# The next pair's receptance projection issued ahead of the inverse's level 16, with narrower Gram, sample and table waits

**Profile.** How to read it: one execution, slowest core, us unless ns; L and a number is a source line. 1 busy time by engine, 2 the same in 40 slices (tenths; PEclk the granted TensorE clock), 3 DMA queues, 4 the chain that set the end, 5 groups by cost and what they waited for, 6 DMA issues and landing times.

```text
span 1181.2 us, 27213 instructions; the slowest of 8 cores (1168.7 to 1181.2 us)
## 1 busy us (share of the span) xinstructions
PE 1044.0 (88%) x12400; PEld 913.6 (77%) x12400; DVE 467.8 (40%) x1044; ACT 324.0 (27%) x552; POOL 141.7 (12%) x84
## 2 busy tenths in 40 slices
PE   5699999999797898988998999989989947899996
PEld 3589696969677868878788688678787746799996
DVE  1631506060435455545454554544554542110001
ACT  4342414141343043232441430432323300210000
POOL 0000000000220122022121201210220200000000
PEclk9699898989899899999899998899899966788988
DMA  8140303030122013021111120230220172589451
GB/s 242 35 127 22 100 2 120 1 103 1 52 56 42 20 58 59 3 77 42 55 28 38 57 44 21 57 60 3 71 47 2 25 224 81 161 242 299 164 172 43
DMA packets 73619, 90.22 MB, mean 76 GB/s; under 512 B 54160, under 2 KB 56416, under 8 KB 71328
## 3 DMA queue, kind: packets, MB, share of 16 engines
q1 hardware_dynamic: 72416, 85.84, 25.8%
q0 software_dynamic: 1088, 2.64, 0.8%
HBM read 80.06 MB, written 8.40 MB: 75 GB/s over the span
## 4 chain that ended last, share of the span: by engine, by line
PE 74%; DVE 10%; ACT 6%; issue 6%; DMA 2%; SPq 1%; DVEq 0%; ACTq 0%
PE bank L569 72%; ACT phase L1021 3%; ACT L1017 1%; DVE phase L1429 1%; PE bank L831 1%; DVE x_low L1318 1%; DVE phase L1321 1%; ACT wv_high L1028 1%; DMA gram_relay<-phase 1%; DMA phase<-in_w_glo 1%; DMA phase<-gram_relay 1%; SPq L401 1%; DVE phase L1449 1%; PE bank L808 1%; DVE phase L1428 0%
## 5 line engine op out<-in xcount | busy, mean ns | idle before, releaser
L569 PE MATMUL bank<-phase 64*64 64x64 f32 (+3 forms) x4504 | 227.0, 237 | 44.7 <-DVE phase L1449 15.0
L569 PEld LDWEIGHTS bank<-phase 64*64 64x64 f32 (+3 forms) x4504 | 181.1, 143 | 102.1 <-issue 55.6
L569 PE MATMUL bank<-phase,kept 64*64 64x64 f32 (+2 forms) x2368 | 223.4, 272 | 13.8 <-ACT phase L1021 10.6
L569 PEld LDWEIGHTS bank<-phase,kept 64*64 64x64 f32 (+1 forms) x2368 | 192.6, 176 | 24.5 <-DMA kept<-in_consts 6.5
L569 PE MATMUL bank<-kept 128*128 128x129 f32 (+5 forms) x816 | 160.9, 333 | 13.0 <-ACT phase L1021 6.8
L569 PEld LDWEIGHTS bank<-kept 128*128 128x128 f32 (+3 forms) x816 | 109.7, 191 | 52.6 <-issue 26.4
L569 PE MATMUL bank<-kept,phase 64*64 64x64 f32 (+2 forms) x2072 | 101.0, 243 | 33.0 <-issue 32.6
L569 PE MATMUL bank<-x_high,wk_high 128*128 128x342 f32 x312 | 109.8, 352 | 19.4 <-DVE x_low L1318 16.7
L569 PEld LDWEIGHTS bank<-kept,phase 64*64 64x64 f32 (+2 forms) x2072 | 93.1, 157 | 37.7 <-issue 36.1
L1021 ACT ACTIVATE phase<-bank,kept 128x342 f32<-128x342 f32 (+2 forms) x120 | 63.2, 537 | 184.6 <-PE bank L569 183.1
L569 PE MATMUL bank<-x_low,wk_high 128*128 128x342 f32 x312 | 103.0, 330 | 0.0
(11 more groups left out here) (150 smaller groups left out, 1225.4 us busy)
## 6 DMA issues: line engine op xcount, KB each, us to landing
kept<-in_w_gu SPq DMA_DIRECT2D x44, 512.0 KB, 20.3
kept<-in_w_pair SPq DMA_DIRECT2D x32, 512.0 KB, 6.3
kept<-in_w_d SPq DMA_DIRECT2D x8, 1408.0 KB, 9.8
kept<-in_w_gla SPq DMA_DIRECT2D x8, 1024.0 KB, 6.7
phase<-in_xT SPq DMA_DIRECT2D x8, 513.0 KB, 10.4
kept<-in_w_gla SPq DMA_DIRECT2D x8, 512.0 KB, 7.2
gram_relay<-phase SPq DMA_DIRECT2D x16, 256.0 KB, 3.9
kept<-in_w_o SPq DMA_DIRECT2D x8, 512.0 KB, 10.3
```

The source lines that it names most:

```text
L569: return nc.tensor.matmul(out, lhsT, rhs, start=start, stop=stop)
```

**Old kernel.**

| | before |
|---|---|
| time, median of 3 (lowest to highest) | 1176.22 us (1172.89 to 1177.21) |
| the profiled execution: its own time, its span | 1183.18 us, 1181.2 us |
| PE busy | 1044.0 us (88%) |
| DVE busy | 467.8 us (40%) |
| ACT busy | 324.0 us (27%) |
| POOL busy | 141.7 us (12%) |
| share of PE in the chain that ended last | 74% |
| mean granted clock of the eight cores | 0.894 to 0.905 |

**Task.**

```python
r, k, v, w_lo, a_lo = split_cols(token_shift(xn @ w_in, prev @ w_in, mu), SHIFT_SIZES)
decay = exp(-exp(-softplus(-(w0 + tanh(w_lo) @ w2)) - 0.5))
a  = sigmoid(a0 + a_lo @ a2)
kk = normalise_per_head(k * k_k)
k  = k * (1 + (a - 1) * k_a)
# per head, 16 heads of 64, tokens in order:
#   S_t = S_(t-1) (diag(w_t) - kk_t^T (a_t * kk_t)) + v_t^T k_t ;  o_t = S_t r_t
out = groupnorm(o) * g + b + sum(r * k * r_k) * v
merged = sigmoid(gate_a) * out + sigmoid(gate_b) * gla_out
```

**Change tried.** The eight receptance matmuls of the next pair go from the first slots to the second phase of the pair before, right ahead of the wait for the dense inverse; their two evacuations (ACT, DVE) follow, and bank 6 is waited for ahead of level 16's second set of products. With them gone from the slots, the other jobs are spread anew over the same 32 slots. The Gram products wait for the last state update and the first half of AR instead of the whole previous output; DVE masks the Gram products before it adds the state part. The three sample operations on DVE move from slot 7 to slots 5, 7 and 9. ScalarE's load of the Ln/Exp table moves from behind A to right before the Ln.

```diff
--- before.py
+++ after.py
@@ -118,11 +118,11 @@
 LOW_RANK = [(job, b, 0, 1) for job in "WA" for b in FULL]
 OWN_R = [("R", 6, kt, KT) for kt in range(KT)]
 PRODUCTS = [("K", b, kt, KT) for b in FULL for kt in range(KT)] + \
-           OWN_R[0:2] + [x for pair in zip(LOW_RANK, OWN_R[2:]) for x in pair] + [("N", b, 0, 1) for b in FULL] + \
+           OWN_R + LOW_RANK + [("N", b, 0, 1) for b in FULL] + \
            [("V", b, kt, KT) for b in FULL for kt in range(KT)]
 COST = {"W": 4 * 342, "A": 4 * 342, "N": 4 * 342, "K": 3 * 342, "V": 3 * 342, "R": 4 * RC}
 TAIL = KT
-HEAD = 3 * KT
+HEAD = 4 * KT
 SPREAD = len(PRODUCTS) - TAIL
 
 KEYS_FIRST = (16, 17)
@@ -708,7 +708,7 @@
                 if job == "R" and kt == 0:
                     pe.wait_ge(pw["R"], i * 16 + 16)
                     if i:
-                        taken_after(i - 1, "M1")
+                        pe.wait_ge(solved_ready, i * 2)
                 if job == "N" and b == 0:
                     pe.wait_ge(ksq, i + 1)
                 if job in "KV":
@@ -744,8 +744,6 @@
                     q = c - C0
                     if q == 0:
                         taken_after(i, "own")
-                        if i + 1 < NP:
-                            pe.wait_ge(r_ready, i + 2)
                     for e, r in enumerate(HALVES):
                         th, m = token_place(c, e)
                         out = bank[OUT_BANK[q]][r, 0:CR]
@@ -762,7 +760,7 @@
                     taken_after(i, "own")
                     mm(bank[7][:, 0:HD], KKB, SW[:, i, :], True, True)
                     mm(bank[7][:, HD:2 * HD], BONES, VD, True, True).then_inc(smp_bc, 1)
-                if s == 11:
+                if s == 13:
                     pe.wait_ge(smp_new, i + 1)
                     for r in HALVES:
                         last = mm(bank[7][r, 2 * HD:2 * HD + 1], SW[r, i, :], SV[r, Q_R:Q_R + 1], True, True)
@@ -776,9 +774,9 @@
                 for m in range(3):
                     projection(i, SPREAD + m)
                 pe.wait_ge(be_ready, i + 1)
+                pe.wait_ge(ar_ready, i * 2 + 1)
                 if i:
-                    pe.wait_ge(o_ready, i)
-                pe.wait_ge(ar_ready, i * 2 + 2)
+                    pe.wait_ge(s_ready, i * (NC + 1))
 
                 def gram(banks, lhs):
                     last = [None, None]
@@ -803,6 +801,8 @@
                 def queries_turned(hf):
                     if hf:
                         pe.wait_ge(gram_ready, i * 2 + 1)
+                    elif i:
+                        pe.wait_ge(o_ready, i)
                     for c in range(0, 8, 2):
                         cc = 8 * hf + c
                         last = nc.tensor.transpose(bank[QUERIES_BANK[hf]][:, c * CR:(c + 2) * CR],
@@ -811,6 +811,7 @@
 
                 def own_grams():
                     pe.wait_ge(tr_ready, i * 4 + 3)
+                    pe.wait_ge(ar_ready, i * 2 + 2)
                     for g, src in enumerate((BE, KE)):
                         for q in range(OC):
                             cc = C0 + q
@@ -881,6 +882,7 @@
                 pe.wait_ge(rkr, i + 1)
                 head_sums(("bonus", i), RK, 2)
                 keys(KEYS_FIRST)
+                keys(range(3 * KT, 4 * KT))
 
                 pe.wait_ge(own_taken, i + 1)
                 pe.wait_ge(x_dense, i + 1)
@@ -900,6 +902,8 @@
                     if lv == 0:
                         pe.wait_ge(solved_ready, i * 2 + 2)
                         pe.wait_ge(y_dense, i + 1)
+                        if i + 1 < NP:
+                            pe.wait_ge(r_ready, i + 2)
                     for hf in range(2):
                         pe.wait_ge(inv_c, i * 4 + 2 * lv + hf + 1)
                         if lv == 0:
@@ -1133,7 +1137,14 @@
                     act.wait_ge(out_of[2], JOB[2, ("K", i)])
                 f(T0[:, 1 + c0:1 + c0 + n], bank[b][:, 0:n], ACT.Copy, scale=PAR[:, i, mu:mu + 1]).then_inc(mu_ready, 1)
 
+            def receptance_mix(i):
+                act.wait_ge(r_done, i + 1)
+                f(T0R, bank[6][:, 0:RC], ACT.Copy, scale=PAR[:, i, P_MUR:P_MUR + 1]).then_inc(mu_ready, 1)
+
             def first_phase(i, s):
+                if s == 0 and i == 0:
+                    receptance_mix(0)
+
                 def tanh(dst, job, b, bias):
                     c0, n = TB[b]
                     act.wait_ge(done[b], JOB[b, (job, i)])
@@ -1147,16 +1158,12 @@
                         tanh(LD, "W", b, P_HW0)
                     if s == ENDS["A", b] + 1:
                         tanh(A, "A", b, P_HA0)
-                    if b == 2 and s == ENDS["R", 6] + 1:
-                        act.wait_ge(r_done, i + 1)
-                        f(T0R, bank[6][:, 0:RC], ACT.Copy, scale=PAR[:, i, P_MUR:P_MUR + 1]).then_inc(mu_ready, 1)
                     if s == ENDS["V", b] + 1:
                         mix(i, "V", b, P_MUV)
                 if s == ENDS["A", 2] + 1:
                     for b in FULL:
                         act.wait_ge(out_of[b], JOB[b, ("A", i)])
                     f(A, A, ACT.Copy, bias=1.0).then_inc(rate_ready, 1)
-                    tables(LN_EXP)
                 if s == ENDS["W", 2] + 5:
                     act.wait_ge(ldr, i + 1)
                     f(EP[:, :, 1:65], B.rearrange("p (c t) -> p c t", t=CR), ACT.Exp).then_inc(ept, 1)
@@ -1168,6 +1175,7 @@
                 if s == ENDS["N", 2] + 2:
                     for b in FULL:
                         act.wait_ge(out_of[b], JOB[b, ("N", i)])
+                    tables(LN_EXP)
                     f(EM, EM, ACT.Ln).then_inc(kln, 1)
                     act.wait_ge(kln, i + 1)
                     f(EM, EM, ACT.Exp, scale=-0.5).then_inc(knorm, 1)
@@ -1231,6 +1239,7 @@
                 f(TG, bank[2][:, 0:NO], ACT.Tanh, scale=0.5).then_inc(out_of[2], 1)
                 if i + 1 < NP:
                     pair_high(i + 1, "V")
+                    receptance_mix(i + 1)
                 for hf in range(2):
                     what = f"U{hf}"
                     act.wait_ge(after_done, i * len(AFTER) + AFTER.index(what) + 1)
@@ -1398,10 +1407,19 @@
                 dve.wait_ge(g_stored, h * 32 + 32)
 
             def keys_out(i, b):
-                shift(K, b, ("K", i), T0, PAR[:, i, P_CMUK:P_CMUK + 1], 3 + 7 * i + b + 1)
+                shift(K, b, ("K", i), T0, PAR[:, i, P_CMUK:P_CMUK + 1], 3 + 7 * i + b + 2)
+
+            def receptance_out(i):
+                rest = PAR[:, i, P_CMUR:P_CMUR + 1]
+                dve.wait_ge(mu_ready, 3 + 7 * i + 1)
+                V_.scalar_tensor_tensor(R[:, 0:OWN], bank[6][:, 1:1 + OWN], rest, T0R[:, 0:OWN], ALU.mult, ALU.add)
+                V_.scalar_tensor_tensor(R[:, OWN:NO], bank[6][:, RC - 2:RC - 1], rest, T0R[:, RC - 1:RC],
+                                        ALU.mult, ALU.add).then_inc(r_ready, 1)
 
             def first_phase(i, s):
                 mu0 = 3 + 7 * i
+                if s == 0 and i == 0:
+                    receptance_out(0)
 
                 def par1(j):
                     return PAR[:, i, j:j + 1]
@@ -1410,12 +1428,6 @@
                     if s == 0 and (i == 0 or b == 2):
                         keys_out(i, b)
                 for b in FULL:
-                    if b == 2 and s == ENDS["R", 6] + 1:
-                        dve.wait_ge(mu_ready, mu0 + 4)
-                        V_.scalar_tensor_tensor(R[:, 0:OWN], bank[6][:, 1:1 + OWN], par1(P_CMUR), T0R[:, 0:OWN],
-                                                ALU.mult, ALU.add)
-                        V_.scalar_tensor_tensor(R[:, OWN:NO], bank[6][:, RC - 2:RC - 1], par1(P_CMUR), T0R[:, RC - 1:RC],
-                                                ALU.mult, ALU.add).then_inc(r_ready, 1)
                     if s == ENDS["V", b] + 1:
                         shift(V, b, ("V", i), T0, par1(P_CMUV), mu0 + 4 + b + 1)
                     if s == ENDS["N", b] + 1:
@@ -1448,13 +1460,14 @@
                     dve.wait_ge(s_done, i * NC + c + 1)
                     V_.scalar_tensor_tensor(SS[(c + 1) % 2], bank[3][:, 0:HD], DC[:, c:c + 1], NS[:, c, :],
                                             ALU.mult, ALU.add).then_inc(s_ready, 1)
-                if s == 7:
-
+                if s == 5:
                     dve.wait_ge(smp_bc, i + 1)
                     dve.wait_ge(smp_dec, i + 1)
                     step(V_.tensor_scalar(SW[:, i, :], SW[:, i, :], SV[:, Q_W:Q_W + 1], None, ALU.mult))
+                if s == 7:
                     step(V_.scalar_tensor_tensor(SW[:, i, :], bank[7][:, 0:HD], SV[:, Q_KA:Q_KA + 1], SW[:, i, :],
                                                  ALU.mult, ALU.add))
+                if s == 9:
                     V_.scalar_tensor_tensor(SW[:, i, :], bank[7][:, HD:2 * HD], SV[:, Q_KP:Q_KP + 1], SW[:, i, :],
                                             ALU.mult, ALU.add).then_inc(smp_new, 1)
 
@@ -1505,17 +1518,27 @@
 
             def second_phase(i):
                 if i:
```

(38 more changed lines are left out.)

**Predicted.** The prediction took TensorE to set the pace of the pair stages. Its terms, 13.7 us (receptance), 6.3 us (Gram wait) and 1 us (clock), summed to 21 us off, so 1155 us, range 1146 to 1168 us.

**After the run.** Run time went down by 1.7%.

| | before | after |
|---|---|---|
| time, median | 1176.22 us (1172.89 to 1177.21) | 1154.74 us (1154.2 to 1157.58, 4 runs) |
| ratio after to before, 95% interval | | 0.9829 [0.9806, 0.9853] |
| the profiled execution: its own time, its span | 1183.18 us, 1181.2 us | 1157.58 us, 1155.8 us |
| PE busy | 1044.0 us (88%) | 1040.9 us (90%) |
| mean granted clock of the eight cores | 0.894 to 0.905 | 0.895 to 0.914 |

What follows compares the result with a forecast made beforehand.

Steps and rivals of the forecast that it cites:

- 1.95 us leave the chunk slots: 7 x 1.95 = 13.7 us: Receptance products of pairs 1 to 7 move from the slots into the 3.01 us gap ahead of level 16, saving 13.7 us.
- 1 us for a clock that falls less: At the gap ahead of the level-16 products: the shorter gap lowers the clock less, worth 1 us.
- Gram term: Gram products no longer wait for DVE's add of the previous pair's state part: 7.2 us at most, 6.3 us counted.
- Sample and table parts, counted as zero: In the slots: scan two slots sooner, sample operations spread, but PE has less under the scan: zero; table load not mentioned.
- The way to the other side: Slots without receptance wait for DVE at scan and state updates: 22 us, ending at 1177 us; no chance of its own.

**Why the time was forecast right and the account of it was not.**

The time came out at 1154.74 us for a forecast of 1155 us. Three terms made that sum: 13.7 us for receptance products taken out of the slots, 6.3 us for the narrowed Gram wait, 1 us for the clock. Only the second held, and that the total came out is luck. Below, the gap is TensorE's (PE's) idle time right ahead of the level-16 products of a pair, the level-16 stretch runs from these products to DVE's first state update, and the slots run from there to the next pair's first Gram mask: 16 state updates with projections between them.

- **The main cause of the gain is a filled gap that keeps TensorE's clock up, not work taken from the slots.** With eight unread products of the same shape added in the gap of each of seven pairs, and receptance still computed in the slots, the kernel took 1161.0 us, ratio 0.9882 [0.9847, 0.9917], although it had more to do; with receptance really moved there it was 1164.6 us, ratio 0.9897 [0.9868, 0.9925]. The level-16 stretch ran at full clock in 43 of 56 cases (seven pairs, eight cores) with either filling and in 1 of 56 before; at full clock it takes 24.1 us, otherwise 25.8 us before the change. The idle time ahead of it had gone from 3.3 to 1.6 us (medians).
- **The step that failed: "1.95 us leave the chunk slots: 7 x 1.95 = 13.7 us".** The size of the products was right (1.97 us in the trace after) and they did fit the gap, with the second phase nearly as long (175.2 and 176.6 us in seven pairs from the first Gram mask to level 16). But the slots did not shorten by what left them. With receptance moved alone they shortened by 4.5 us, all of it behind the sixteenth state update, where PE's wait for the state part also fell, from 7.2 to 1.7 us; the sixteen updates took 185.7 us for 182.1, at a granted clock of 0.780 for 0.891. Two things show in the traces. Sixteen updates took no less than 24.9 us per pair in any of them: 25.0 us with receptance in the slots and the clock at full, PE busy for 22.3 us of that, and 25.1 us with receptance gone and the clock at 0.80, so that fewer products do not shorten a pair that is already there. And in the pair that was read, PE was at half clock for 17.1 us instead of 6.8 and busy throughout, and the updates took 27.9 instead of 26.3 us. Whether that lower clock comes of the missing products or of the new spread of the others was not run apart. With filling and Gram part together and receptance left in the slots the kernel took 1155.38 us, ratio 0.9831 [0.9792, 0.9869] against 0.9829 [0.9806, 0.9853] for the full change: what the change adds to these two gives nothing that these times resolve.
- **"1 us for a clock that falls less" was about a tenth of it.** The level-16 stretches together fell by 10.2 us at unchanged work. The prediction shows no working for its 1 us. Its own pair had a price: the 64 products right behind the gap took 2.89 us, 64 of the same kind later in the stretch 2.08 us, a difference of 0.8 us, which comes once in each of seven pairs and is still only a part of the stretch. So the errors cancelled: the slots, for which 13.7 us and the Gram term's 6.3 us were forecast, gave 13.2 us together, 7 us short, and the level-16 stretches gave 9 us more than the 1 us.
- **The Gram term, 6.3 us, held.** The prediction did not say why 6.3 and not 7.2. The narrowed waits alone gave 1167.35 us, ratio 0.992 [0.9891, 0.9949], 9 us; the 7.2 us wait is gone and the slots fell by 7.5 us. They do not add fully to the move: when receptance is moved alone, PE waits only 1.7 us there, and the two together, with the sample and table parts as before, took 1159.78 us, 15 us off by the ratio, for 12 and 9 us apart.
- **Sample and table parts, counted as zero, seem worth something with receptance moved.** With both put back the kernel took 1159.78 us, 0.9872 [0.9828, 0.9917] for 0.9829; its slots took 8.3 us more. The intervals overlap, so the size is not settled, nor which of the two does it.
- **The way to the other side that the prediction named is real but small here.** It was that without receptance the slots wait for DVE, 22 us more in all. The wait at the scan did grow (1.64 us for 0.88 us in the pair read), but all of PE's waits for the state update grew by 1.1 us, from 13.0 to 14.1 us. With receptance computed behind the inverse instead, and the gap left open, they were 23.2 us and the kernel 1177.81 us, all gain lost; 13.8 us of that are the products themselves.
- **The table load.** ScalarE's load took 1.28 us in every case, before and after the change. The Trainium skill, page "ScalarE: Activation LUTs", section "What ACT_TABLE_LOAD costs", gives 1283 ns, which agrees, and a drain of 1380 ns more, which does not show: before the change a load stood between two other operations with at most 0.02 us on either side (below), and the measurement decides.

```profile
585.28 1.06 ACT L1021 ACTIVATE phase<-phase 128x1025 f32<-128x1025 f32 x1
586.36 1.28 ACT L1017 ACT_TABLE_LOAD   x1
587.65 0.37 ACT L1021 ACTIVATE kept<-bank,kept 128x131 f32<-128x131 f32 x1
```

**What to carry to other kernels.**

An idle gap of TensorE of about 3 us cost twice here, once in the wait and once in the slower products behind it: price it from stretches of the same work at either clock, and try unread products in the gap before moving real ones, for they tell apart what the clock gives and what the move gives. Work that leaves a stretch which waits for another engine need not be a saving, and the clock there may be lower afterwards, as it was here (0.780 for 0.891); look at the granted clock and the waits of the place that the work leaves, not only of the one it goes to. A total that comes out right is no proof of its terms: run each part alone.

**What was not expected of the hardware.**

- More products made the kernel faster: 56 of them on each core, about 1.96 us for each eight, that nobody reads took 14 us off.
- How strongly the clock behind a gap follows the gap's filling: with median gaps of 3.28 to 3.43 us, 0 or 1 of 56 stretches behind them ran at full clock; with 1.52 to 1.75 us, 37 to 43 of 56 did.
- Fewer products between the first and the sixteenth state update took longer with receptance moved alone: 27.9 us with 154 PE instructions at clock 0.70 in the longest cases, 26.3 us with 164 at 0.87 to 0.94 in the same pairs before; in the mean of all 56 cases 26.5 us for 26.0 us.
- A third level of the granted clock, 0.81, stood in the last stretch of all eight cores of the profiled execution before the change, 72.3 us of 184.1 us in the mean, and that stretch took 10 to 12 us longer than in the traces without it.
